# The last two operations of a layer norm go to GpSimd, in four stages of a three-block network

**Profiler page.** The page is one execution under the profiler, slowest core; times in us unless marked ns, Lnnn a source line. Parts: engine busy times, 40 slices in busy tenths (PEclk is TensorE's granted clock), DMA queues, the critical chain, the costliest instruction groups (busy, mean ns, idle before and its releaser), DMA issues. The chain is left out here.

```text
span 3154.3 us, 41234 instructions
## 1 busy us (share of the span) xinstructions
PE 2626.2 (83%) x16401; PEld 1907.3 (60%) x16401; DVE 1984.8 (63%) x2672; ACT 928.8 (29%) x1003; POOL 237.1 (8%) x151
## 2 busy tenths in 40 slices
PE   1799899759999969778599994999794599999991
PEld 0344598526778734444377783796443488788880
DVE  6655255658764428542676635786723599899983
ACT  0400111102221012441222200433200377677771
POOL 0000000100000010000000000000000122232322
PEclk9899899879999989999799997999896699999995
DMA  7221000326553271000665424231306299999963
GB/s 319 95 80 43 6 4 4 116 101 196 176 176 115 106 256 56 37 1 14 200 183 177 148 100 147 76 97 55 133 14 251 100 357 362 360 359 355 359 249 122
DMA packets 249676, 481.60 MB, mean 153 GB/s; under 512 B 35030, under 2 KB 198382, under 8 KB 236233
## 3 DMA queue, kind: packets, MB, share of 16 engines
q1 hardware_dynamic: 225096, 454.11, 40.8%
q0 software_dynamic: 14368, 23.79, 2.2%
q10 hardware_dynamic: 10082, 1.83, 0.3%
HBM read 473.25 MB, written 36.87 MB: 162 GB/s over the span
## 5 line engine op out<-in xcount | busy, mean ns | idle before, releaser
L49 PE MATMUL ffn_bank<-ffn_xT_high,ffn_wi_high 128*128 128x512 f32 x704 | 281.0, 399 | 6.3 <-ACT ffn_xT L405 3.6
L50 PE MATMUL ffn_bank<-ffn_xT_low,ffn_wi_high 128*128 128x512 f32 x704 | 275.0, 391 | 0.0
L51 PE MATMUL ffn_bank<-ffn_xT_high,ffn_wi_low 128*128 128x512 f32 x704 | 274.8, 390 | 0.0
L399 ACT CAST ffn_wi_high<-ffn_wi 128x2048 fp32r<-128x2048 f32 x44 | 84.0, 1909 | 375.5 <-DMA ffn_wi<-in_ffn_w_in 352.4
L479 DVE SCALAR_TENSOR_TENSOR ffn_nsum<-ffn_nw,ffn_cond,ffn_nsum 128x256 f32<-128x256 f32 x336 | 163.0, 485 | 12.0
L49 PEld LDWEIGHTS ffn_bank<-ffn_xT_high,ffn_wi_high 128*128 128x128 f32 x704 | 132.5, 188 | 54.6 <-issue 17.4
L43 DVE TENSOR_TENSOR moe_g_low<-moe_g,exp_g_high 128x4096 fp32r<-128x4096 f32 x32 | 141.5, 4421 | 19.6 <-ACT exp_g_high L2797 19.5
L51 PEld LDWEIGHTS ffn_bank<-ffn_xT_high,ffn_wi_low 128*128 128x128 f32 x704 | 132.7, 189 | 28.5
L50 PEld LDWEIGHTS ffn_bank<-ffn_xT_low,ffn_wi_high 128*128 128x128 f32 x704 | 132.8, 189 | 26.0
L43 DVE TENSOR_TENSOR moe_u_low<-moe_u,exp_u_high 128x4096 fp32r<-128x4096 f32 x32 | 141.5, 4422 | 3.8 <-ACT exp_u_high L2797 3.6
L43 DVE TENSOR_TENSOR ffn_wi_low<-ffn_wi,ffn_wi_high 128x2048 fp32r<-128x2048 f32 x44 | 100.8, 2291 | 67.5 <-ACT ffn_wi_high L399 67.5
(11 more groups left out here) (587 smaller groups left out, 5877.4 us busy)
## 6 DMA issues: line engine op xcount, KB each, us to landing
moe_g<-in_w_e_gate SPq DMA_DIRECT2D x32, 2048.0 KB, 9.3
moe_u<-in_w_e_up SPq DMA_DIRECT2D x32, 2048.0 KB, 9.6
moe_d<-in_w_e_down SPq DMA_DIRECT2D x32, 2048.0 KB, 9.3
ffn_wi<-in_ffn_w_in SPq DMA_DIRECT2D x88, 512.0 KB, 5.2
mod_ring<-in_ada_w SPq DMA_DIRECT2D x8, 3072.0 KB, 22.5
ffn_nw<-in_ada_w SPq DMA_DIRECT2D x24, 1024.0 KB
ffn_nw<-in_w_ada SPq DMA_DIRECT2D x24, 1024.0 KB
ffn_wo<-in_ffn_w_out SPq DMA_DIRECT2D x44, 512.0 KB, 3.3
```

The lines of the kernel that those rows point to most:

```text
L49: nc.tensor.matmul(out, w[0], x[0], start=start, stop=False, **kw)
L50: nc.tensor.matmul(out, w[0], x[1], start=False, stop=False, **kw)
L51: return nc.tensor.matmul(out, w[1], x[0], start=False, stop=stop, **kw)
L399: nc.scalar.copy(wi_high[h][:, :, :, :], wi[h][:, :, :, :]).then_inc(s["wi_highs"], 1)
```

**Starting point.**

| what | value |
|---|---|
| time, median of 3 runs | 3156.08 us (3154.21 to 3178.82) |
| time of the profiled execution | 3156.08 us |
| its span, first to last instruction | 3154.3 us |
| TensorE matmul busy | 2626.2 us (83%) |
| VectorE busy | 1984.8 us (63%) |
| ScalarE busy | 928.8 us (29%) |
| GpSimd busy | 237.1 us (8%) |
| mean granted TensorE clock | 0.931 |
| VectorE busy in the norm of the time mix, 651 to 687 us | 29.35 of 36.00 us |
| VectorE busy in the norm of the first feed-forward, 1086 to 1119 us | 28.73 of 33.00 us |

**Reference program.**

```python
def _layernorm(x, g, b):
    xf = x.astype(jnp.float32)
    mu = xf.mean(-1, keepdims=True)
    var = jnp.square(xf - mu).mean(-1, keepdims=True)
    y = (xf - mu) * lax.rsqrt(var + LN_EPS) * g.astype(jnp.float32) + b.astype(jnp.float32)
    return y.astype(x.dtype)
...
        x = _layernorm(DEEPNORM_ALPHA * x + (1 + gt1) * y, ln_g[i, 0], ln_b[i, 0])
...
        y = _swiglu(hin, ffn_w_in[i], ffn_w_out[i])
        x = _layernorm(DEEPNORM_ALPHA * x + (1 + gt2) * y, ln_g[i, 1], ln_b[i, 1])
```

**Patch.** VectorE now applies the mean and 1/root in one `tensor_scalar` of 1024 elements, and signals `scaled`. GpSimd, in a new helper `affine_rows`, multiplies the tile by g, waits for its own result, adds b and signals `normed`, which the store waits for. All four stages that call `deepnorm_rows` also call `affine_rows` at the end of GpSimd's program. `steps` is the counter of VectorE's chained operations, which `link` waits on. The diff, cut to its core:

```diff
@@ deepnorm_rows
         dve.wait_ge(root, t + 1)
         link(nc.vector.reciprocal(rstd[:, t:t + 1], rstd[:, t:t + 1]))
-        link(nc.vector.scalar_tensor_tensor(out=y[:, t, :], in0=y[:, t, :], scalar=mv[:, t, 0:1], in1=g[:, :], op0=ALU.subtract, op1=ALU.mult))
-        nc.vector.scalar_tensor_tensor(out=y[:, t, :], in0=y[:, t, :], scalar=rstd[:, t:t + 1], in1=b[:, :], op0=ALU.mult, op1=ALU.add).then_inc(normed, 1)
+        nc.vector.tensor_scalar(y[:, t, :], y[:, t, :], mv[:, t, 0:1], rstd[:, t:t + 1], ALU.subtract, ALU.mult).then_inc(scaled, 1)
+
+
+def affine_rows(nc, pool, y, g, b, v_loaded, scaled, g_done, normed):
+
+    pool.wait_ge(*v_loaded)
+    for t in range(NT):
+        pool.wait_ge(scaled, t + 1)
+        nc.gpsimd.tensor_tensor(y[:, t, :], y[:, t, :], g[:, :], ALU.mult).then_inc(g_done, 1)
+        pool.wait_ge(g_done, t + 1)
+        nc.gpsimd.tensor_tensor(y[:, t, :], y[:, t, :], b[:, :], ALU.add).then_inc(normed, 1)
@@ swiglu, GpSimd (the same call in rwkv_finish and in dsa)
                 pool.dma_start(b[:, :], spread(ln_b)).then_inc(s["v_loaded"], 16)
+                affine_rows(nc, pool, y, g, b, (s["v_loaded"], 16 * 3), s["scaled"], s["g_done"], s["normed"])
```

More of the change, by code:

```diff
@@ L238, in swiglu @@
         names = """x_loaded ident_loaded sc_loaded v_loaded sc_done xT_psum xT_done xT_split hidden sil_done act_done down_used
-                   y_psum steps root var_done normed stored wi_highs wi_split wo_highs wo_split act_steps
+                   y_psum steps root var_done scaled g_done normed stored wi_highs wi_split wo_highs wo_split act_steps
                    x_again_loaded cond_loaded sig_done cond_done nsteps nsum_done n_psum nrow_done"""
@@ L441, in _ @@
                 nc.vector.memset(marks[:, 3:4], 0.0).then_inc(s["nrow_done"], 2)
-                for i in range(2):
-                    nc.vector.memset(marks[:, 4 + i:5 + i], 0.0).then_inc(nstored[i], 16)
+                for b in range(2):
+                    nc.vector.memset(marks[:, 4 + b:5 + b], 0.0).then_inc(nstored[b], 16)
                 nc.vector.memset(ones[:, :], 1.0).then_inc(s["cond_done"], 1)
@@ L520, in _, with deepnorm_rows @@
                 dve.wait_ge(s["x_again_loaded"], 16 * NT)
[L521 to L527, removed]
+                deepnorm_rows(nc, dve, link, lambda t, j: bank[2 * t + j], s["y_psum"], x_again, gt, y, st, mv, rstd,
+                              s["var_done"], s["root"], s["scaled"])
+def deepnorm_rows(nc, dve, link, bank_of, y_psum, x, gt, y, st, mv, rstd, var_done, root, scaled):
     for t in range(NT):
@@ L1236, in rwkv_finish @@
     var_done = room.sem("var_done")
+    scaled = room.sem("scaled")
+    g_done = room.sem("g_done")
     normed = room.sem("normed")
@@ L1261, in _ @@
                 nc.gpsimd.tensor_tensor(H(V[:, t, :]), H(V[:, t, :]), wide(BON[:, t, :]), ALU.mult).then_inc(bonus_done, 1)
+            affine_rows(nc, pool, y, g, b, (v_loaded, 16 * 3), scaled, g_done, normed)
         @block.tensor
@@ L1324, in _ @@
             link(nc.vector.tensor_scalar(gt[:, :], gt[:, :], 1.0, None, ALU.add))
-            deepnorm_rows(nc, dve, link, lambda t, j: bank[2 * (t % 3) + j], y_psum, x, gt, y, g, b, (v_loaded, 16 * 3), st, mv, rstd, var_done, root, normed)
+            deepnorm_rows(nc, dve, link, lambda t, j: bank[2 * (t % 3) + j], y_psum, x, gt, y, st, mv, rstd, var_done, root, scaled)
 def rwkv(nc, x_in, mod, w, ln_g, ln_b, ident_dram, masks_dram, x_out):
@@ L1424, in dsa @@
                    score_psum relu_done relu_used sel_done ready qlat_psum qlat_done l_psum l_taken max_done p_done
-                   pt_psum pt_done olat_psum olat_done o_psum o_done steps oT_psum oT_done y_psum var_done root normed stored sc_loaded"""
+                   pt_psum pt_done olat_psum olat_done o_psum o_done steps oT_psum oT_done y_psum var_done root scaled g_done normed stored sc_loaded"""
         s = {n: room.sem(n) for n in names.split()}
@@ L1481, in _ @@
                     pool.dma_start(bias[:, h, :], skew_dram[start:start + P * (SKEW - 1)].rearrange("(p u) -> p u", p=P)[:, 0:T]).then_inc(s["bias_loaded"], 16)
+                affine_rows(nc, pool, y, g, b, (s["v_loaded"], 16 * 5), s["scaled"], s["g_done"], s["normed"])
             @block.tensor
@@ L1751, in _ @@
                 finish(HEADS - 1)
-                deepnorm_rows(nc, dve, link, lambda t, j: bank[2 * (t % 3) + j], s["y_psum"], x, gt, y, g, b, (s["v_loaded"], 16 * 5), st, mv, rstd,
-                              s["var_done"], s["root"], s["normed"])
+                deepnorm_rows(nc, dve, link, lambda t, j: bank[2 * (t % 3) + j], s["y_psum"], x, gt, y, st, mv, rstd,
+                              s["var_done"], s["root"], s["scaled"])
 PT_OFF = [0, T, 2 * T, T + 384]
```

**Estimate beforehand.** VectorE was taken to pace the norms, with its additions waiting for GpSimd: a stage of 5.9 + 3 x 8.0 + 4.5 = 34.4 us against 31.0, four stages 14 us more, about 15 with signalling. Forecast 3171 us, range 3157 to 3185.

**Effect.** The edit cost 0.64% of the run time.

The changed kernel took 3191.58 us (median of 15 runs), and the kernel before 3169.68 us beside it (15 runs). The ratio is 1.0064, with a 95% interval of 1.0044 to 1.0086: 20 us slower, between 14 and 27. The 15 runs of the kernel before spread from 3154.21 to 3178.82 us, so the median of its first three, 3156.08 us, lay near the fast end of the spread.

A forecast was written before the change was run, and what follows sets the result against it.

The forecast's parts named there:

- VectorE sets the pace of the norms: In all four stages: the attention's tiles end 7.74 us apart on VectorE, so four tiles take about 31.0 us.
- The lock read from another stage: Near the kernel's end, a VectorE operation beside GpSimd took 3.19 us, not 1.285; in the norms, residual additions would wait.
- The size of a stage: Each of four norm stages: 5.9 + 3 x 8.0 + 4.5 = 34.4 us against 31.0, so 3.4 us more.
- three terms: A stage's sum: 5.9 us for the first tile, 3 x 8.0 us for further tiles, 4.5 us for GpSimd's end.
- some signalling on top: Over the four stages: signalling added to 14 us, making about 15 us.
- The first term: A stage's first tile: two VectorE operations of 1.285 us leave, a 0.69 us tensor_scalar comes, making about 5.9 us.
- The tile step: From the first tile's end, each tile needs 8.0 us in place of 7.74.
- Its first part: Within the tile step: GpSimd's two operations and two additions in turn, about 2.2 + 0.7 + 2.2 + 0.7 us.
- the second part: Within the tile step: 0.7 us of statistics, 0.8 us of small operations and 0.7 us for the tensor_scalar.
- The two GpSimd operations after the last tile: At each stage's end: two GpSimd operations alone behind the last tile, 4.5 us.
- The way to the other side: If GpSimd doesn't hold up the additions, a stage takes 4 x 5.9 + 4.5 = 28.1 us; four save about 12: 3145 us.

**Why the prediction was right in its mechanism and too low in its number.**

**The main cause.** The kernel became slower because GpSimd's operations hold up VectorE's residual additions, which read two SBUF operands (the lock, in what follows), and because a stage's last tile ends in two slow GpSimd operations with nothing beside them. While GpSimd worked on a tile, the next tile's two additions took 2.3 and 1.3 us in place of 0.69 us. With the gated half left in PSUM as the addition's second operand, and all else as in the changed kernel, they took 0.69 us again, the tile step (from one tile's `tensor_scalar` to the next) fell from 8.2 to 5.95 us, and the kernel went from 1.0064 to 0.9961 of before.

Relief, lock and last tile account for the four norms, each from its first reciprocal to the end of its last operation. In the first three tiles of a stage VectorE loses two operations of 1.285 us for one of 0.81 us. This is worth 21.4 us (measured with the operand in PSUM and the last tile left to VectorE). The lock takes 26.9 us (measured by moving the operand to PSUM), and the last tile's GpSimd operations take 12.4 us (measured with only that tile on GpSimd). Together: -21.4 + 26.9 + 12.4 = +17.9 us, which is what the traces of before and after differ by in the norms. A kernel that isn't in this sum, with the operand in SBUF and only the first three tiles on GpSimd, should then lose -21.4 + 26.9 = 5.5 us, and its traces show 5.6 us.

**VectorE sets the pace of the norms: right.** In each stage the next tile's first VectorE operation follows the last one of the tile before, and with the operand in PSUM all of VectorE's gain showed in the tile step (7.74 us before, 5.95 us then).

**The lock read from another stage: right.** The forecast took it from two lines near the kernel's end, where a VectorE operation beside GpSimd took 3.19 us and its like elsewhere 1.285 us. In the norms each addition ends 0.54 to 0.56 us after the GpSimd operation it meets, while statistics (one SBUF operand) and the multiplication from PSUM go on at 0.69 us. The Trainium skill, "SBUF — State Buffer", section "Who interferes with whom", says the same: a DVE instruction with two SBUF inputs contends with a GpSimd instruction that reads SBUF, and one with at most one SBUF input, outside the two-port modes, does not. This case's traces agree, with 2.33 us for the addition on two SBUF operands and 0.69 us for the one with an operand in PSUM.

**The size of a stage: too small.** The forecast added 3.4 us per stage, from three terms, and "some signalling on top"; the traces show 4.4 to 4.5 us.

- The first term, 5.9 us for a tile that GpSimd doesn't hold up, was right (5.95 us with the operand in PSUM).
- The tile step was put at 8.0 us and measured 8.15 to 8.37 us. Its first part, GpSimd's two operations and the two additions in turn, was put at 5.8 us and took 5.72 to 5.93 us, but by two errors that cancel: a GpSimd operation took 2.34 us and not the 2.2 us read as the difference of two ends, and an addition ran on for 0.54 to 0.56 us behind it and not for its whole 0.7 us. What was too small is the second part, 2.2 us in the forecast and 2.44 us measured. Half of the excess is the `tensor_scalar`, 0.81 us and not the 0.69 us of one with a constant. The other half is the small operations, put at 0.8 us as what the old step leaves. That is a slip of the sum: six operations of 0.69 us and two of 1.285 us leave 1.0 us of the 7.74 us. Three steps were so 0.6 to 0.7 us longer than forecast.
- The two GpSimd operations after the last tile were put at 4.5 us and took 4.84 us (from the end of the `tensor_scalar` at 1526.30 to 1531.14 us in the attention).

So the 15 us of the forecast are 17.9 us in the traces, and 20 (14 to 27) us by the times.

**The starting point: the step that failed, and why the time left the range.** The forecast set its 15 us on 3156.08 us, the median of three runs. Fifteen runs put the kernel before at 3169.68 us. Of the 20.6 us between the 3171 us of the forecast and the 3191.58 us measured, 13.6 us are this, and the rest is the size of the terms and the spread. From 3169.68 us, the same 15 us with the same 14 us either way would have held the measured time; from 3156.08 us, the 17.9 us of the traces would not. As a ratio the forecast was 1.0047, inside the measured 1.0044 to 1.0086. The forecast gives no reason for the width of its range, 3157 to 3185 us, and names no allowance for the spread of the starting point, which the three runs already showed (3154.21 to 3178.82 us). The time tends to go with the granted TensorE clock here: the execution of 3156.08 us had a mean of 0.931, and 29 later runs of the same kernel, of 3162.78 to 3178.69 us, had 0.923 to 0.930.

**The way to the other side: its condition was tested.** The forecast said that the kernel would save 12 us if GpSimd didn't hold up the additions. With the operand in PSUM that condition held, and the kernel was 12 (7 to 18) us faster than before; in the four norms of the traces it is 9.0 us.

**What to carry to other kernels.**

What an operation moved to an idle engine saves can be lost to what that engine shares with the one it relieves: here the relief was worth 21.4 us in four stages and the sharing cost 26.9 us, and one operand in PSUM took the sharing away. The last tile of a stage has nothing to overlap with, so the slower engine shouldn't have it: a `tensor_scalar` of 0.81 us and two GpSimd operations of 2.34 us, in place of two VectorE operations of 1.285 us, cost 12.4 us in the four stages by themselves. A blocked operation stands in the profile as a long busy one, so compare the mean of a shape before and after; the engine's busy share stayed at 62 to 63% here.

**What the runs showed of the hardware.**

- The lock isn't quite a handover from end to end. Of two operations that meet, VectorE's addition ran on for only 0.54 to 0.56 us after the end of GpSimd's, where the whole of it takes 0.69 us; and GpSimd's addition of b started before VectorE's waiting addition was done and took 2.67 us in most tiles in place of 2.34 us, only 0.33 us more.
- A `tensor_scalar` of 128x1024 with two scalars from SBUF, one to subtract and one to multiply by, took 0.81 us, and one that adds a constant 0.69 us, both in float32.
- GpSimd's `tensor_tensor` of 128x1024 in float32 took 2.34 us alone, 1.8 times VectorE's 1.285 us for a `scalar_tensor_tensor` of that shape. The Trainium skill, "GPSIMD Engine Reference", section "Engine selection", puts GpSimd at about twice VectorE's time for elementwise work on two inputs; the trace is near it.
- A `tensor_scalar` on 128x1 started at 1491.55 us, while GpSimd's operation ran to 1491.89 us, and took its usual 0.15 us (with the addition's operand in PSUM). Size seems to matter: in the time mix of the kernel before, where GpSimd multiplies four tiles, two on 128x16 took 0.75 and 0.50 us, and 0.17 us when GpSimd was done. Two `tensor_tensor` operations of VectorE on 128x1024 took 2.88 and 2.81 us there, and 1.22 us afterwards, so the lock also shows in a stage that the change leaves as it was.
